# Bias rows of a hybrid attention kernel written to the token partitions out of SBUF, not by way of a table in memory outside

## The chip, the cores and the metric

The kernel runs on the 8 cores of one Trainium2 chip, all 8 with the same program and each with its own 32 of the 256 tokens. The metric is the device time of one execution in microseconds, that of the slowest core; lower is better.

## The reference, cut to what matters

One layer over 256 tokens of width 2048: three attentions side by side (a differential one with 8 heads, a sparse one with 16 heads in 4 groups, one over a memory of 256 tokens), merged by gates, projected and normalised, then a layer that picks 128 experts (8 heads of 16) for each token out of tables of 16384 rows. The change touches the relative position bias alone, which the differential and the sparse attention add to their scores:

```python
dist = qpos[:, None] - kpos[None, :]
bias = jnp.moveaxis(rel_tab[rel_bucket(dist)], -1, 0)
s = jnp.einsum('bhmqd,bhmkd->bhmqk', q_blk, kh).astype(jnp.float32) * scale + bias[:, None]
p = masked_softmax(s, dist >= 0)
```

For each of the 24 heads the bias is a function of the distance between query and key, so the rows of neighbouring queries are the same row, shifted by one.

## The kernel before

**Tiling.** All arithmetic is in 32-bit floats. A core has 32 tokens; work over its own tokens is laid over the 128 partitions as 4 bands of 32 tokens (`BANDS` = 4, `ROWS` = 32). The 24 heads lie as 4 bands times 6 quads (`QUADS` = 6): head 4q + j is in band j at quad q. Keys and values are computed by every core for all 256 tokens.

**The weight stream.** All weights come as 176 chunks of 1 MB (`STREAM`), in a fixed order, into a ring of 8 slots in SBUF. SP issues chunk n (L355) as soon as TensorE has used chunk n - 8 (`s_used`). "Heavy" chunks (keys and values) are multiplied as three products of a high and a low part: ACT copies the high part of a half chunk (`high(n)`, L400), POOL subtracts it to get the low part (L372), and PE multiplies (`heavy`, L657 and L660). In the first part of the program a heavy chunk comes after every three light ones, and ACT copies the keys of a heavy chunk out of PSUM with `key_copy(n)`.

**The bias.** PE multiplies the table with a one-hot matrix and gives a PSUM tile of 24 heads (partitions) x 288 values (`BIAS_W` = 256 + 32). ACT copies it to the SBUF tile `rows_sb` (24 partitions, one head in each) and stores it in memory outside as `bias_rows` (L439). After `high(4)` and `key_copy(3)` ACT waits for the store and issues four loads (L446), one for each band j: partition 32j + r, quad q gets the 256 values of head 4q + j from position r on. The result, `bias`, is 128 partitions x 6 quads x 256 values. VectorE waits for all four loads ahead of the first use, `dve.wait_ge(s_bias, 4 * 16)`, in the differential scores (L1048).

**The order around the change.** The ACT queue is written out by hand: the steps `high(n + 1)`, `key_copy(n)` for n = 4, then 5 to 10, then the copy of the queries `q_sb`, for which PE waits before the next group of heavy chunks (`pe.wait_ge(s_q, 1)`), then n = 11 to 13. In the profile's rows the copies made by `copy` all stand under L400, whatever calls it.

**After the stream.** The last chunks give the expert queries. POOL issues 64 indirect loads of expert rows, one row for each partition (L386), VectorE takes dot products (L1241), and PE mixes (L984); a normalisation and one store end the program.

Of the kernel before, what the change touches and what calls it, by code (L numbers as in the profile page):

```python
# [24 lines left out]
F32 = mybir.dt.float32  # L25
# [8 lines left out]
T = 256  # L34
TT = T // P
ROWS = T // CORES
BANDS = P // ROWS
# [10 lines left out]
HEADS = A_HEADS + B_HEADS  # L48
QUADS = HEADS // BANDS
BIAS_W = T + ROWS  # L50
# [74 lines left out]
def build(nc, x_t, packed, x_own, mem_t, stream, gate_lam, onehot_tab, keys_t, ln_params, band_id, u_tab, v_tab, out):  # L125
    ctx = ExitStack()
    with ctx:
        def sem(name):
            return ctx.enter_context(nc.semaphore(name))
# [11 lines left out]
        def cut(pieces, off, n, height):  # L141
            first, _, tensor = next(x for x in pieces if x[0] <= off and off + n <= x[1])
            return tensor[0:height, off - first:off - first + n]

        ps = ctx.enter_context(nc.psum_tensor("ps", [P, 8, 512], F32))
        bias_rows = nc.dram_tensor("bias_rows", [HEADS, BIAS_W], F32, kind="Internal")

        def at(off, n, height=P):
            return cut(parts, off, n, height)
# [34 lines left out]
        rows_sb = at(O_RAW + 1472, BIAS_W, HEADS)  # L184
# [10 lines left out]
        bias = at(O_BIAS, QUADS * T).rearrange("p (q k) -> p q k", q=QUADS)  # L195
# [48 lines left out]
        def scratch(n):  # L244
# [43 lines left out]
            "own_x_and_constants_landed", "gate_weights_and_lambda_landed", "bias_table_landed", "memory_landed",  # L288
            "late_constants_landed"))
        s_fill = sem("constants_filled")  # L290
        s_rows, s_rowc, s_rowd, s_bias = (sem(n) for n in (
            "bias_rows_ready", "bias_rows_copied", "bias_rows_stored", "bias_landed"))
        s_gl, s_gates = sem("gate_logits_ready"), sem("gates_ready")
        s_lam, s_lame = sem("lambda_sums_ready"), sem("lambda_exp_done")
        s_qm, s_qmt, s_qmtc, s_q, s_qt, s_qtc = (sem(n) for n in (
# [45 lines left out]
        def used_by(name, i):  # L341

            return SLOT[name, i] + 1
# [46 lines left out]
        def _(act):  # L390
# [8 lines left out]
            def copy(dst, src, **kw):  # L399
                return act.activation(dst, src, ACT.Copy, **kw)  # L400
# [5 lines left out]
            def high(n):  # L406

                slot = SLOT[HEAVY[n]] % RING
                act.wait_ge(s_ring[slot], 16 * (SLOT[HEAVY[n]] // RING + 1))
                for h in range(2):  # L410
                    part = slice(h * (HW // 2), (h + 1) * (HW // 2))

                    if n and h == 0:
                        act.wait_ge(s_half, n)
                    elif n:
                        act.wait_ge(s_used, used_by(*HEAVY[n - 1]))
                    copy(w_hi[:, part], ring[slot][:, part]).then_inc(s_hi, 1)

            def key_copy(n):
                name, i, dst = ("k_diff", n, k_diff) if n < 8 else ("k_nsa", n - 8, k_nsa)  # L420
                act.wait_ge(s_used, used_by(name, i))
                copy(dst[:, i, :], ps[:, 2 + n % 2, 0:T]).then_inc(s_kev, 1)
# [6 lines left out]
            for n in range(3):  # L429
                high(n + 1)  # L430
                key_copy(n)
# [3 lines left out]

            act.wait_ge(s_rows, 1)
            copy(rows_sb, ps[0:HEADS, 7, 0:BIAS_W]).then_inc(s_rowc, 1)
            act.wait_ge(s_rowc, 1)
            act.dma_start(bias_rows.ap(), rows_sb).then_inc(s_rowd, 16)  # L439
            act.wait_ge(s_gl, 1)  # L440
            act.activation(gates.rearrange("p b g -> p (b g)"), ps[:, 6, 0:12], ACT.Sigmoid).then_inc(s_gates, 1)
            high(4)
            key_copy(3)
            act.wait_ge(s_rowd, 16)
            for j in range(BANDS):
                act.dma_start(bias[ROWS * j:ROWS * (j + 1)],  # L446
                              bass.AP(bias_rows, j * BIAS_W, [[1, ROWS], [BANDS * BIAS_W, QUADS], [1, T]])
                              ).then_inc(s_bias, 16)
            act.wait_ge(s_lam, 1)
            act.activation(lam_tmp[:, 2:4], lam_tmp[:, 0:2], ACT.Exp).then_inc(s_lame, 1)  # L450
            high(5)
            key_copy(4)
            act.wait_ge(s_qmt, 1)
            copy(qt_mem.rearrange("p s r -> p (s r)"), ps[:, 5, 0:T]).then_inc(s_qmtc, 1)
            for n in range(5, 11):
                high(n + 1)
                key_copy(n)
            act.wait_ge(s_used, used_by("q", DC - 1))
            copy(q_sb, ps[:, 1, :], scale=A_DQK ** -0.5).then_inc(s_q, 1)
            for n in range(11, 14):  # L460
# [529 lines left out]
        def _(dve):  # L990
# [51 lines left out]
            dve.tensor_scalar(e_mem, e_mem, mem_sum, None, ALU.mult).then_inc(s_mp, 1)  # L1042


            dve.wait_ge(s_bias, 4 * 16)
            dve.wait_ge(s_ds, 1)
            for q in range(2):
                dve.tensor_tensor(e_diff[:, q], ps[:, 5:7, q * T:(q + 1) * T],  # L1048
# [308 lines left out]
```

## Time and profile before

| | us |
|---|---|
| median of 3 runs | 789.98 (789.46 to 791.2) |
| the profiled execution's own time | 788.92 |
| its span, slowest core (core 7) | 787.1 |
| spans of the 8 cores | 782.8 to 787.1 |
| busy PE / POOL / DVE / ACT, core 7 | 489.8 / 221.7 / 153.8 / 113.7 |
| bytes moved by the core's 16 DMA engines | 259.99 MB, mean 330 GB/s |

The span runs from the first to the last instruction of a core; the execution's own time has 1.8 us around it. The rows below are of core 7, the slowest. A DMA share of 1.00 in a window means that all 16 DMA engines had a packet under way all the time.

### The profile page before, as it was taken

Reading aid. Unit: us, or ns where it says so; the run is one execution under the profiler, and the core shown is the slowest. Engines: PE = TensorE matmul, PEld = TensorE weight load, DVE = VectorE, ACT = ScalarE, POOL = GpSimd, SP = SyncE. Lnnn points to the kernel's source line nnn. Section 1 sums busy time; section 2 is a strip of 40 time slices with the busy share of each in tenths; the row PEclk is TensorE's granted clock in tenths of the full one; section 3 lists DMA queues with packets and bytes.
Section 4 is the critical chain, followed back from the end, with each engine's and each line's share of the span. In section 5 each row is a group of like instructions: output and inputs, shape, how many; then the busy total and the mean of one; then the engine's idle time right before and its main releaser. Section 6 shows DMA issues by size and latency. Waiting matters only on the chain.

```text
span 787.1 us, 7481 instructions; the slowest of 8 cores (782.8 to 787.1 us)
## 1 busy us (share of the span) xinstructions
PE 489.8 (62%) x3279; PEld 258.0 (33%) x3279; DVE 153.8 (20%) x273; ACT 113.7 (14%) x186; POOL 221.7 (28%) x127
## 2 busy tenths in 40 slices
PE   0398759888969958977499578556640000166555
PEld 0177547667745634535265011002210000000000
DVE  1100000100001081100212000001249987500001
ACT  2113121213131132111333000001010000000000
POOL 0124243426242224222240000000065883322200
PEclk9998988999989988988799556556655555555555
DMA  8999999999999999999989999999999999999994
GB/s 266 341 341 341 321 327 341 336 341 342 330 345 337 343 331 341 337 341 336 332 276 343 339 347 344 324 344 345 341 318 334 345 343 341 336 337 341 341 328 177
DMA packets 36673, 259.99 MB, mean 330 GB/s; under 512 B 4063, under 2 KB 4892, under 8 KB 5404
## 3 DMA queue, kind: packets, MB, share of 16 engines
q1 hardware_dynamic: 25920, 187.57, 70.3%
q0 software_dynamic: 9216, 67.11, 25.0%
q10 hardware_dynamic: 1504, 4.82, 2.0%
q8 instruction: 26, 0.43, 0.2%
q14 instruction: 7, 0.06, 0.0%
HBM read 259.20 MB, written 0.29 MB: 330 GB/s over the span
## 4 chain that ended last, share of the span: by engine, by line
DMA 66%; PE 21%; POOL 6%; ACT 2%; DVE 2%; issue 1%; SPq 0%; POOLq 0%; ACTq 0%
DMA raw_ring<-in_stream 48%; DMA raw_ring<-in_v_tab,work 14%; PE ps L660 8%; PE ps L657 6%; DMA raw_ring<-in_u_tab,work 4%; POOL low_ring L372 4%; PE ps L619 3%; ACT high_weights L400 2%; POOL raw_ring L386 2%; PE ps L827 1%; PE ps L739 1%; POOL main L386 1%; PE ps L984 1%; DVE main L1241 1%; POOL work L386 1%
## 5 line engine op out<-in xcount | busy, mean ns | idle before, releaser
L372 POOL TENSOR_TENSOR low_ring<-raw_ring,high_weights 128x1024 fp32r<-128x1024 f32 x56 | 131.4, 2365 | 281.6 <-ACT high_weights L400 281.5
L619 PE MATMUL ps<-raw_ring,main 128*32 128x512 f32 x832 | 129.0, 725 | 39.3 <-DMA raw_ring<-in_stream 38.1
L660 PE MATMUL ps<-split_x,high_weights 128*128 128x256 f32 x512 | 110.1, 316 | 33.4 <-POOL low_ring L372 33.1
L984 PE MATMUL ps<-raw_ring,main 128*32 128x512 f32 x176 | 41.6, 1037 | 122.8 <-DVE main L1245 99.1
L660 PEld LDWEIGHTS ps<-split_x,high_weights 128*128 128x128 f32 x512 | 93.3, 223 | 47.1 <-issue 45.4
L400 ACT ACTIVATE high_weights<-raw_ring 128x1024 fp32r<-128x1024 f32 x56 | 56.4, 1051 | 270.5 <-DMA raw_ring<-in_stream 261.8
L660 PE MATMUL ps<-split_x,low_ring 128*128 128x256 f32 x256 | 79.7, 311 | 0.0
L657 PE MATMUL ps<-high_weights,split_x 128*128 128x512 f32 x192 | 60.6, 442 | 28.0 <-POOL low_ring L372 28.0
L386 POOL DMA_INDIRECT main<-in_u_tab,work x9 | 16.8, 1870 | 169.7 <-DVE work L1225 160.7
L619 PEld LDWEIGHTS ps<-raw_ring,main 128*32 128x32 f32 x832 | 21.6, 118 | 116.4 <-DMA raw_ring<-in_stream 81.7
L660 PEld LDWEIGHTS ps<-split_x,low_ring 128*128 128x128 f32 x256 | 57.0, 222 | 0.0
L984 PEld LDWEIGHTS ps<-raw_ring,main 128*32 128x32 f32 x176 | 4.4, 139 | 158.6 <-DVE main L1245 99.5
L657 PEld LDWEIGHTS ps<-high_weights,split_x 128*128 128x128 f32 x192 | 40.4, 216 | 42.7 <-issue 19.1
L400 ACT ACTIVATE main<-ps 128x256 f32<-128x256 f32 (+4 forms) x64 | 24.9, 420 | 120.1 <-PE ps L634 36.4
L1241 DVE CUSTOM_DVE_ANT_0 main<-raw_ring,main 128x2048 f32<-128x2048 f32 x17 | 39.0, 2292 | 7.6 <-DMA raw_ring<-in_u_tab,work 6.4
L386 POOL DMA_INDIRECT raw_ring<-in_v_tab,work x22 | 25.2, 1146 | 39.9 <-PE ps L984 28.4
L968 PE MATMUL ps<-raw_ring,main 128*32 128x256 f32 x256 | 24.6, 534 | 13.7 <-DMA raw_ring<-in_stream 13.7
L657 PE MATMUL ps<-low_ring,split_x 128*128 128x512 f32 x96 | 32.8, 426 | 0.0
L1167 DVE SCALAR_TENSOR_TENSOR main<-main,ps 128x512 f32<-128x512 f32 x2 | 1.4, 688 | 145.8 <-PE ps L984 96.6
L386 POOL DMA_INDIRECT raw_ring<-in_u_tab,work x17 | 27.6, 1622 | 4.6 <-issue 4.3
L676 PE MATMUL ps<-raw_ring,main 128*32 128x256 f32 x128 | 9.7, 444 | 25.9 <-DMA raw_ring<-in_stream 25.9
L582 ACT ACTIVATE main<-main 128x512 f32<-128x512 f32 x2 | 1.4, 724 | 147.1 <-DVE main L1170 147.1
(176 smaller groups left out, 360.8 us busy)
## 6 DMA issues: line engine op xcount, KB each, us to landing
raw_ring<-in_stream SPq DMA_DIRECT2D x176, 1024.0 KB, 19.8
work<-in_x_t SPq DMA_DIRECT2D x2, 1024.0 KB, 13.3
main<-in_mem_t ACTq DMA_DIRECT2D x1, 2048.0 KB, 18.8
main<-in_keys_t ACTq DMA_DIRECT2D x1, 1024.0 KB
main<-bias_rows ACTq DMA_DIRECT2D x4, 192.0 KB, 19.6
main<-in_packed SPq DMA_DIRECT2D x1, 631.0 KB, 19.9
main<-in_gate_lam ACTq DMA_DIRECT2D x1, 512.0 KB, 9.6
raw_ring<-in_v_tab,work POOLq DMA_INDIRECT x22, 38.0
```

The costliest lines, as they stand in the source:

```text
L372: pool.tensor_tensor(ring_lo[slot][:, part], ring[slot][:, part], w_hi[:, part].bitcast(F32), ALU.subtract).then_inc(s_split, 1)
L386: pool.indirect_dma_start(nest[m % NEST], None, table, bass.IndirectOffsetOnAxis(ap=pick_u[:, m % PICKS:m % PICKS + 1], axis=0)).then_inc( ...
L400: return act.activation(dst, src, ACT.Copy, **kw)
L619: last = pe.matmul(ps[ROWS * j:ROWS * (j + 1), bank, :], rows_t, w[:, BAND * j:BAND * (j + 1)], start=first, stop=final)
L657: last = pe.matmul(ps[:, 2 + t, :], x[:, 4 * (i % 4) + c, t * P:(t + 1) * P], w[:, c, :], start=first and i % 4 + c == 0, stop=final and i ...
L660: last = pe.matmul(ps[:, 2 + at_n % 2, 0:T], w[:, c, :], x[:, c, :], start=first and c == 0, stop=final and c == DC - 1)
L676: last = pe.matmul(ps[ROWS * j:ROWS * (j + 1), 4, 0:M_DH], xq[:, 2 * i + c, :], w[:, c, M_DH * j:M_DH * (j + 1)], start=i + c == 0, stop=i ...
L739: last = pe.matmul(ps[:, 4, 0:T], r_t[:, c, :], memt[:, c, :], start=c == 0, stop=c == DC - 1)
L827: last = pe.matmul(ps[ROWS * m:ROWS * (m + 1), 1, 0:M_DH], r_t[:, 2 * k + c, ROWS * m:ROWS * (m + 1)], w[:, c, M_DH * m:M_DH * (m + 1)], s ...
L968: last = pe.matmul(ps[ROWS * j:ROWS * (j + 1), 1 + h, 0:T], rows_of[:, c % 4, c // 4, :], w[:, k, T * j:T * (j + 1)], start=c == 0, stop=c ...
L984: last = pe.matmul(ps[ROWS * j:ROWS * (j + 1), 0, :], spread[:, m, :], nest[g % NEST][:, BAND * j:BAND * (j + 1)], start=m == 0, stop=m == ...
L1241: dve.tensor_tensor_reduce(dot_out, nest[m % NEST], x_rep, 1.0, 0.0, ALU.mult, ALU.add, hidden[:, m:m + 1]).then_inc(s_dot, 1)
```

## The change

The table in memory outside is gone, with its store, the wait for it and the four loads. In their place a function `shift_bias(q)` issues four transfers on ACT's queue, one for each band j: the source is the one partition of `rows_sb` that holds head 4q + j, read 32 times, each time one value further on; the destination is the 32 partitions of band j at quad q, 256 values in each. It is called in the loop over n = 5 to 10, after `key_copy(n)`, with q = n - 5: 6 calls, 24 transfers. ACT waits on its own copy of `rows_sb` at the place where the loads stood. VectorE waits for 24 transfers.

```diff
-        bias_rows = nc.dram_tensor("bias_rows", [HEADS, BIAS_W], F32, kind="Internal")
...
+            def shift_bias(q):
+                for j in range(BANDS):
+                    row = rows_sb[BANDS * q + j:BANDS * q + j + 1, :]
+                    act.dma_start(bias[ROWS * j:ROWS * (j + 1), q, :],
+                                  bass.AP(row.tensor, row.offset, [[row.ap[0][0], 1], [1, ROWS], [1, T]])
+                                  ).then_inc(s_bias, 16)
+
...
             copy(rows_sb, ps[0:HEADS, 7, 0:BIAS_W]).then_inc(s_rowc, 1)
-            act.wait_ge(s_rowc, 1)
-            act.dma_start(bias_rows.ap(), rows_sb).then_inc(s_rowd, 16)
             act.wait_ge(s_gl, 1)
             act.activation(gates.rearrange("p b g -> p (b g)"), ps[:, 6, 0:12], ACT.Sigmoid).then_inc(s_gates, 1)
             high(4)
             key_copy(3)
-            act.wait_ge(s_rowd, 16)
-            for j in range(BANDS):
-                act.dma_start(bias[ROWS * j:ROWS * (j + 1)],
-                              bass.AP(bias_rows, j * BIAS_W, [[1, ROWS], [BANDS * BIAS_W, QUADS], [1, T]])
-                              ).then_inc(s_bias, 16)
+            act.wait_ge(s_rowc, 1)
             act.wait_ge(s_lam, 1)
...
             for n in range(5, 11):
                 high(n + 1)
                 key_copy(n)
+                shift_bias(n - 5)
...
-            dve.wait_ge(s_bias, 4 * 16)
+            dve.wait_ge(s_bias, HEADS * 16)
             dve.wait_ge(s_ds, 1)
```

## Rows read from the trace of the kernel before

**Rows 1.** Page part 2: DMA share and rate in 40 slices of 19.7 us.
```profile
DMA  8999999999999999999989999999999999999994
GB/s 266 341 341 341 321 327 341 336 341 342 330 345 337 343 331 341 337 341 336 332 276 343 339 347 344 324 344 345 341 318 334 345 343 341 336 337 341 341 328 177
```
**Rows 2.** Windows: busy us (and instructions) of each engine, granted clock, DMA share, rate.
```profile
64.00:88.00 24.00, 20.36 (x285) 15.54 (x284) 0.00 (x0) 6.57 (x10) 7.43 (x4) 0.92 1.00 339
88.00:112.00 24.00, 20.29 (x146) 15.99 (x146) 0.66 (x2) 4.04 (x6) 7.28 (x4) 0.86 0.99 314
112.00:136.00 24.00, 19.35 (x140) 15.52 (x136) 1.38 (x2) 4.55 (x6) 9.39 (x4) 0.86 1.00 340
...
400.00:410.00 10.00, 9.96 (x95) 6.84 (x90) 2.96 (x10) 4.00 (x7) 5.25 (x3) 1.00 0.87 249
```
**Rows 3.** Page part 4 and the chain in order of time: start, length, what.
```profile
DMA 66%; PE 21%; POOL 6%; ACT 2%; DVE 2%; issue 1%; SPq 0%; POOLq 0%; ACTq 0%
...
160.44 15.54 DMA raw_ring<-in_stream
176.00 1.07 ACT high_weights L400
...
187.95 6.00 PE ps L660 x48
193.97 10.10 DMA raw_ring<-in_stream
```
**Rows 4.** DMA queues, 88 to 112 us: packets, MB, share; q1 SP's, q10 ACT's.
```profile
q1 hardware_dynamic: 921, 6.73, 84.7%
q10 hardware_dynamic: 830, 0.79, 14.4%
```
**Rows 5.** The same for 112 to 136 us.
```profile
q1 hardware_dynamic: 1120, 8.15, 100.0%
```
**Rows 6.** The same for 78 to 81 us, in which the store of the rows moves.
```profile
q10 hardware_dynamic: 36, 0.03, 3.0%
```
**Rows 7.** The same for 785 to 788 us, the store of the output alone.
```profile
q1 hardware_dynamic: 144, 0.26, 23.2%
```
**Rows 8.** Issues touching `bias_rows`: time on ACT's queue in ns, minimum/median/maximum; landing.
```profile
L446 ACTq DMA_DIRECT2D main<-bias_rows x4: 341/708/1880, 84.8 to 87.9; - x4
L439 ACTq DMA_DIRECT2D bias_rows<-main x1: 333/333/333, 74.5 to 74.5; - x1
...
DMA to landing us min/median/max: 10.8/19.6/25.3
```
**Rows 9.** Issues of the weight stream, line L355, the same columns, and issue to landing in us.
```profile
L355 SPq DMA_DIRECT2D raw_ring<-in_stream x176: 327/328/5785, 2.1 to 558.1; - x176
...
DMA to landing us min/median/max: 9.1/19.8/36.9
```
**Rows 10.** ACT's timeline: start, length, what, idle before and its releaser.
```profile
113.56 2.00 ACT L400 ACTIVATE high_weights<-raw_ring 128x1024 fp32r<-128x1024 f32 x2 [12.22 <-DMA raw_ring<-in_stream]
115.47 0.36 ACT L400 ACTIVATE main<-ps 128x256 f32<-128x256 f32 x1
125.81 2.01 ACT L400 ACTIVATE high_weights<-raw_ring 128x1024 fp32r<-128x1024 f32 x2 [9.98 <-DMA raw_ring<-in_stream]
...
177.91 0.85 ACT L400 ACTIVATE main<-ps 128x256 f32<-128x256 f32 x2
184.29 1.06 ACT L400 ACTIVATE high_weights<-raw_ring 128x1024 fp32r<-128x1024 f32 x1 [5.52 <-PE ps L660]
```
**Rows 11.** PE's timeline at the first heavy chunk that waits for the query copy.
```profile
179.62 0.47 PE L660 MATMUL ps<-split_x,high_weights 128*128 128x256 f32 x2 [2.54 <-POOL low_ring L372]
```
**Rows 12.** DVE's timeline at the first use of the bias.
```profile
276.32 0.69 DVE L1048 TENSOR_TENSOR main<-ps,main 128x512 f32<-128x512 f32 x1 [8.41 <-PE ps L749]
```

More of the change, by code:

```diff
@@ L290, in build @@
         s_fill = sem("constants_filled")
-        s_rows, s_rowc, s_rowd, s_bias = (sem(n) for n in (
-            "bias_rows_ready", "bias_rows_copied", "bias_rows_stored", "bias_landed"))
+        s_rows, s_rowc, s_bias = (sem(n) for n in ("bias_rows_ready", "bias_rows_copied", "bias_landed"))
         s_gl, s_gates = sem("gate_logits_ready"), sem("gates_ready")
```

## The prediction

> **What bounds the kernel now.** I read the slices of the page first. There the DMA engines are nine tenths busy or more in nearly every slice, mostly at 318 to 347 GB/s, from the first microseconds to the last expert row [rows 1]. The windows, which give the share in hundredths, say 0.99 to 1.00 around the place of the change [rows 2]: no DMA engine ever lacks a packet there. Then the chain that ended last: 66% of it is DMA, and where it passes through PE, POOL or ACT it always falls back to a wait for a chunk of the stream [rows 3]. Even in the one stretch where the share falls, 0.87 at 400 to 410 us [rows 2], the compute that bounds it was started by a chunk that landed, so a stream that is late by x before it makes everything after it late by x. So the currency of this kernel is time on the 16 DMA engines, and a change in the bias transfers counts by the stream packets that they keep from moving. I looked at compute only to see what can hide.
>
> Next, how the engines share that time between the stream (queue q1) and ACT's transfers (q10). In 88 to 112 us, where the four bias loads move, q1 has 6.73 MB in packets of 8 KB, that is 821 packets beside 16 completion packets per chunk, and q10 has 0.79 MB: 768 data packets of 1 KB, and some 62 completion packets [rows 4]. 821 beside 768: **an engine takes the two queues in turn, one packet of 8 KB, one of 1 KB.** With 768 / 16 that is 48 turns per engine. By the shares, a packet of 1 KB holds its engine for 0.144 x 24 us x 16 / 768 = 72 ns, and one of 8 KB for 0.847 x 24 x 16 / 821 = 396 ns [rows 4]. Without the loads 8.15 MB, or 995 packets, take 24 x 16 / 995 = 386 ns each [rows 5].
>
> **What is removed.** (1) The four loads. By share they cost 0.144 x 24 = 3.5 us [rows 4]; by the stream bytes that are missing against the window behind them, 8.15 - 6.73 = 1.42 MB at 340 GB/s, 4.2 us [rows 4, 5]. I take 3.8. (2) The store: 3.0% of 3 us, 0.1 us [rows 6]. (3) ACT's wait for it and the four issues: at 84.8 to 87.9 us, ahead of a copy that then waits some 10 us for a chunk (as in all steps of this loop [rows 10]), so nothing. Before: 3.9 us in all on the bound.
>
> **What is added: 24 transfers of 32 rows of 1 KB.** The bytes written are the same, 0.79 MB, and so are the data packets, 768 of 1 KB. The four loads had 32 rows of partitions as outer dimension and used all 16 engines (62 completion packets, 16 each); the store of 24 rows had 36 packets, so 12 engines with 2 rows each [rows 4, 6]. I read 32 rows as 16 engines with 2 packets each, so again 48 turns per engine, in six groups of four transfers, 8 turns each. The completion packets go from 64 to 384, small: 320 / 16 = 20 more per engine, about 0.2 us by an estimate of 10 ns each.
>
> What is new is the source. Each transfer reads one partition 32 times, and the four of a group read four neighbouring partitions (4q to 4q + 3), so all 16 engines draw on the same small part of SBUF at once. **No row of before shows this.** The nearest rows read SBUF with few engines on each partition: the output, 2 KB from each of 128 partitions, held an engine 0.232 x 3 us x 16 / 128 = 87 ns per packet [rows 7]; the store of the rows, 1.15 KB each, 0.030 x 3 x 16 / 24 = 60 ns [rows 6]. A packet has a fixed part, then; the part that goes with the bytes is between (87 - 60) / 0.875 = 31 ns and 87 / 2 = 44 ns for 1 KB. If a partition group gives out data no faster than one engine takes it, 16 packets of 1 KB need 16 x 31 = 0.50 us at least and 16 x 44 = 0.70 us at most. Alone with the stream a turn would be 386 + 60 = 0.45 us. The slower of the two sets the turn, so the turn is 0.50 to 0.70 us. In that time an engine moves one stream packet, worth 0.386 us without the bias. The cost is 48 x (0.50 - 0.386) = 5.5 us to 48 x (0.70 - 0.386) = 15.1 us. I take 38 ns for 1 KB, the middle of 31 and 44: the turn is 0.608 us and the cost 48 x 0.222 = 10.7 us.
>
> The Trainium skill, "SBUF — State Buffer", section "Door 1: The DMA port swizzle", speaks against this change: four neighbouring partitions lie behind one port, and a transfer confined to them was measured at 27.6 GB/s. An estimate from that page is 37 ns for 1 KB, a turn of 0.594 us, and a net of +6.3 us here; no run here shows it yet.
>
> **Where the bottom of this cost lies.** Reads from SBUF could be cheaper than those from memory outside with no contention at all. Then a packet costs 44 to 60 ns in place of 72 to 79 (3.8 us x 16 / 768), and the added cost is 2.1 to 2.9 us. That is a gain, and is the first rival.
>
> **ACT's queue.** An issue holds it for 0.33 us with 24 rows and with a chunk of 128 [rows 8, 9], and 0.34 to 1.88 us with 192 descriptors [rows 8]. Four issues are 1.3 us, with a bad one among them up to 3; six times that stands behind `key_copy(n)`, ahead of `high(n + 2)`, before which ACT idles 9.98 to 12.22 us for a chunk [rows 10]. Hidden; it would be on the path only if that idle time were gone. The last group is different: it stands ahead of the copy of `q_sb`, at about 178.4 us [rows 10], and PE's next heavy chunk, at 179.62, waits for that copy and for POOL [rows 11]. The copy moves to 178.3 + 1.3 + 0.5 = 180.1, so PE starts 0.5 us later, 2 us with slow issues. Four steps on the chain waits 10.10 us for a chunk [rows 3], which swallows that. Slots come back 0.5 to 2 us later to SP, while a chunk lands 19.8 us after its issue [rows 9], so some 6 chunks (1.05 MB at 340 GB/s is 3.1 us each) stand in the queue. Nothing.
>
> **VectorE's wait** for 24 transfers has the scores' matrix products and the rest of VectorE's work queued behind it. The last group is issued at about 180 us and lands by 200 even at the 19.6 us that the old loads took [rows 8]; the first use is at 276.32 us and waits for PE there [rows 12]. 76 us of slack.
>
> **The sum.** -3.8 - 0.1 + 10.7 + 0.2 = **+7.0 us**. Profiled execution: 788.92 + 7.0 = 795.9 (span 794.1). The median of the runs lies 1.1 above that execution, so 789.98 + 7.0 = **797.0**. From the bounds, 5.5 and 15.1 in place of 10.7: +1.8 to +11.4, 791.8 to 801.4.
>
> **The rivals.** (A) *Source without contention, not slower:* many engines read one partition at full rate and the trip to memory outside is saved. For it: the new source takes load off the memory, the store shows no packet out of line at 60 ns [rows 6], and nothing in this trace has 16 readers on one spot. Against: the engines' own rate, about 40 ns for 1 KB, is a plausible rate for the source too, and 16 of them ask at once. It gives 2.5 + 0.2 - 3.9 = -1.2 us, to -1.8 at 44 ns: 788.8, 788.2 at best, and it decides from the point where a bias packet costs less than about 76 ns. The Trainium skill, "DMA: Bandwidth & Descriptors", section "Why small descriptors are slow (HBM only)", says that transfers inside SBUF escape the penalty of small packets, which would help this rival; no row shows either. (B) *Engines held, the stream not moving meanwhile:* the 16 engines meet at the source in step, so that the time of the source comes on top of the stream: 48 x 0.608 = 29.2 - 3.7 = +25.5, 815.5. Against: each engine is at its own place in the stream. (C) *Absorbed:* the source is slow, but while it holds up the engines the memory recovers and the stream packets after it run faster. The packet of 8 KB stayed at 396 against 386 ns in the window with the loads though the total rate fell from 340 to 314 GB/s [rows 2, 4, 5], which speaks against it. Fully absorbed it ends near 0, 790.0. (D) That the change doesn't do what it says (fewer engines than 16 per transfer): with 8 engines on a group each takes 96 turns of 0.45 us; the other 8 run free, but a chunk is done when its slowest engine is, so the cost would be 96 x 0.06 = 5.8 - 3.7 = +2.1. It lies inside the range and goes with my forecast.
>
> **How the numbers follow.** Forecast with its bounds 0.56, A 0.26, B 0.08, C 0.10. What a measurement of this kernel can tell from no change is about 0.2%, 1.6 us. A lies across that border: 0.14 faster, 0.12 same. C is same. So faster 0.14, same 0.22, slower 0.64. The range is 788.3 to 802: it takes in the forecast's bounds, C and nearly all of A, and leaves out B, a little of A and what lies above 44 ns, some 0.15. The forecast's own range is 791.8 to 801.4.
>
> **What the profile after should show.** In six stretches of about 5 us behind `key_copy(5)` to `key_copy(10)` (from about 116 us on, every 12.5) q1 and q10 packets in equal number, a turn near 0.6 us, so q1 at 215 GB/s against 340, and a q10 packet of 1 KB at 0.2 us and above; 88 to 112 us back at 340. ACT's issues at 0.33 us each, no wait of VectorE on the bias. Rival A shows q10 packets under 76 ns and no dip below 300. If the dips are as deep as forecast and the end doesn't move, the premise that DMA time is the end's currency is wrong.

## The result, and the profile after

The changed kernel takes 787.79 us (median; 786.72 to 788.79) against 789.46 us (788.28 to 791.2) for the kernel before, 19 executions of each: ratio 0.9976, 95% interval 0.9967 to 0.9985. By the ratio that is **1.9 us faster**, 1.2 to 2.6. I had forecast 797.0, 7 us slower.

The profiled execution took 788.2 us, span 786.3 us on core 6. The slices of the page (DMA share, then rate), to hold against [rows 1]:

```profile
DMA  8999999999999999999989999999989999999995
GB/s 262 344 336 332 346 340 332 349 341 341 338 340 338 324 345 338 340 338 341 339 296 335 342 345 335 336 343 342 328 279 330 340 339 345 335 335 343 339 335 198
```

The dip of the fifth and sixth slices is gone (321 and 327 before, 346 and 340 now), and none has come where the new transfers are, 110 to 185 us. The windows (columns as in [rows 2]) say the same: 338 GB/s in 88 to 112 us, where there were 314, and 338 in 112 to 136 us, beside the new transfers, where there were 340.

```profile
88.00:112.00 24.00, 19.98 (x146) 15.15 (x146) 2.16 (x2) 5.48 (x9) 8.56 (x5) 0.88 1.00 338
112.00:136.00 24.00, 21.29 (x160) 15.72 (x160) 2.56 (x4) 2.58 (x5) 8.56 (x4) 0.93 1.00 338
```

The queues in 112 to 136 us, with two of the six groups of transfers (packets, MB, share), against [rows 4]:

```profile
q1 hardware_dynamic: 1078, 7.82, 95.7%
q10 hardware_dynamic: 384, 0.26, 3.4%
```

384 packets are 256 of data and 128 of completion, the small packets that report each engine's part of a transfer as done. A packet holds its engine as long as it is under way on it. With its share of the completions a packet of 1 KB held an engine for 0.034 x 24 x 16 / 256 = **51 ns**, where I had forecast 200 ns and more and the loads from outside had 72. Over all six groups, 110 to 186 us:

```profile
q1 hardware_dynamic: 3468, 25.27, 96.6%
q10 hardware_dynamic: 1152, 0.79, 3.2%
```

3.2% of 76 us is 2.4 us of DMA time, against 3.5 us for the four loads by the same measure (14.4% of 24 us [rows 4]). These shares alone, with 0.1 us for the store, make 1.2 us, the low end of the 1.2 to 2.6 that the change brought. There is no dip of 5 us and no held engine. The issues (time on ACT's queue in ns, landing in us):

```profile
L420 ACTq DMA_DIRECT2D main<-main x24: 509/612/712, 110.0 to 176.3; - x24
...
DMA to landing us min/median/max: 6.2/7.1/8.5
```

An issue takes 0.61 us, not 0.33. It is hidden all the same. The copy of the queries starts at 176.98 us, 0.27 us late behind the last issues, but PE's chunk at 178.07 us has waited 3.08 us for POOL, as in [rows 11]. VectorE's first use of the bias, at 275.36 us, has waited 8.40 us for PE, as in [rows 12].

### The profile page after: what moved, and what is told of

Same layout as the page of the kernel before. It is cut to its first block, busy times and chain, and to the rows that moved or that the text cites. A ratio compares the mean times of both kernels' runs of the same rounds, so it can differ in the third digit from the quotient of the medians.

```text
span 786.3 us, 7501 instructions; the slowest of 8 cores (781.2 to 786.3 us)
## 1 busy us (share of the span) xinstructions
PE 484.0 (62%) x3279; PEld 251.7 (32%) x3279; DVE 154.4 (20%) x273; ACT 113.7 (14%) x186; POOL 223.9 (28%) x127
## 4 chain that ended last, share of the span: by engine, by line
DMA 66%; PE 19%; POOL 7%; ACT 2%; DVE 2%; SPq 2%; issue 1%; POOLq 0%; ACTq 0%
DMA raw_ring<-in_stream 48%; DMA raw_ring<-in_v_tab,work 14%; PE ps L660 7%; PE ps L657 6%; DMA raw_ring<-in_u_tab,work 4%; POOL low_ring L370 4%; PE ps L619 3%; ACT high_weights L398 2%; POOL raw_ring L384 2%; SPq L353 1%; PE ps L827 1%; PE ps L739 1%; POOL main L384 1%; PE ps L984 1%; DVE main L1241 1%
## 5 line engine op out<-in xcount | busy, mean ns | idle before, releaser
L660 PE MATMUL ps<-split_x,high_weights 128*128 128x256 f32 x512 | 104.8, 306 | 39.5 <-POOL low_ring L370 39.5
L660 PEld LDWEIGHTS ps<-split_x,high_weights 128*128 128x128 f32 x512 | 88.9, 213 | 53.0 <-issue 50.8
L660 PE MATMUL ps<-split_x,low_ring 128*128 128x256 f32 x256 | 77.4, 302 | 0.0
L660 PEld LDWEIGHTS ps<-split_x,low_ring 128*128 128x128 f32 x256 | 54.3, 212 | 0.0
L384 POOL DMA_INDIRECT raw_ring<-in_v_tab,work x22 | 30.4, 1382 | 40.8 <-PE ps L984 29.6
L384 POOL DMA_INDIRECT raw_ring<-in_u_tab,work x17 | 25.6, 1505 | 6.6 <-issue 4.6
```

Source lines behind the costliest of these rows:

```text
L384: pool.indirect_dma_start(nest[m % NEST], None, table, bass.IndirectOffsetOnAxis(ap=pick_u[:, m % PICKS:m % PICKS + 1], axis=0)).then_inc( ...
L660: last = pe.matmul(ps[:, 2 + at_n % 2, 0:T], w[:, c, :], x[:, c, :], start=first and c == 0, stop=final and c == DC - 1)
```

## The experiments

Ratios are to the kernel before, measured beside each run, because its own median was 785.0 to 789.6 us in these series. "Over the changed kernel" is the difference to its 0.9976, put in microseconds. Letters like "theory R" are those of the expectations. The first four ask where the 1.9 us come from, the others why the source doesn't hold the engines.

**e1: only the source is undone.** The store and the table are back, the 24 transfers stay where they are and read from outside. Against the changed kernel, `shift_bias` differs in this line:

```diff
-                                  bass.AP(row.tensor, row.offset, [[row.ap[0][0], 1], [1, ROWS], [1, T]])
+                                  bass.AP(bias_rows, (BANDS * q + j) * BIAS_W, [[1, ROWS], [1, T]])
```

> The store to memory outside and its table are back, but the loads are 24 of 32 rows at the places where the change has its transfers, so that only the source differs from the changed kernel. Theory S (the source: a packet of 1 KB out of memory outside holds a DMA engine for some 75 ns, one out of SBUF for some 46): the gain is gone, 789.2 to 789.8, ratio to before 0.9995 to 1.0005, and q10 takes 4.5 to 5.5% of a window of 24 us with two groups, against 3.4% in the changed kernel. Theory P (place and splitting: six short groups disturb the stream less than one stretch of 22 us): the gain stays, 787.6 to 788.2, ratio 0.997 to 0.998.

Measured: ratio 1.0004 (0.9992 to 1.0017). The gain is gone, so it comes from the source and not from the place or the splitting. Its queues in 110 to 186 us:

```profile
q1 hardware_dynamic: 3369, 24.54, 93.7%
q10 hardware_dynamic: 1152, 0.79, 5.1%
```

5.1% is 3.9 us (4.5% and 4.9% on two other cores), where the same number of packets took 2.4 us out of SBUF. Cores 0, 6 and 7 of the changed kernel all have 3.2%. The Trainium skill, "DMA: Bandwidth & Descriptors", section "Why small descriptors are slow (HBM only)", says that transfers inside SBUF don't suffer the penalty of small packets. The 51 against 71 to 81 ns per packet here go the same way.

**e2: all 24 at the old place**, one behind the other after `key_copy(3)`.

```diff
             act.wait_ge(s_rowc, 1)
+            for q in range(QUADS):
+                shift_bias(q)
...
-                shift_bias(n - 5)
```

> The 24 transfers out of SBUF are issued one behind the other at the old place, after key_copy(3), so that 768 packets ask without a pause. Theory S: 787.6 to 788.2, as the changed kernel. Theory P: the gain is lost for the most part, 789. On how long they take: if one engine's rate is all that a group of partitions gives (36 to 38 ns for 1 KB) the 24 take 28 us; if only the turns between the queues count (48 of 0.43 us) 21 us; if ACT's issues set it (24 of 0.62 us) 15 to 18 us. If the engines were held at the source as I had forecast, the stream would fall under 300 GB/s in that stretch and the time would be 792 or more.

Measured: ratio 0.9972 (0.9962 to 0.9982), as the changed kernel: the place doesn't matter. The queues in its middle, 90 to 110 us:

```profile
q1 hardware_dynamic: 875, 6.37, 89.5%
q10 hardware_dynamic: 876, 0.60, 9.2%
```

875 packets beside 876: the two queues take turns, **and a completion packet takes a turn like any other**. That is 54.7 turns per engine in 20 us, 0.366 us each, where a turn is one packet of each queue. A transfer of 32 rows has three turns per engine (2 data, 1 completion), 1.10 us for 32 KB; 72 turns in all are 26 us, which is none of the three lengths expected. What it asks of its source is 0.60 MB in 20 us, 30 GB/s, and not the 37 GB/s (16 packets of 1 KB in a turn of 0.446 us) of my forecast.

**e3: the sources of a group are apart**, so that the four transfers of a group read four different groups of partitions.

```diff
-            def shift_bias(q):
+            def shift_bias(k):
                 for j in range(BANDS):
+                    q = (k + j) % QUADS
```

> The same 24 transfers at the same places, but the four of a group read partitions that are four or more apart (heads 4q + j with a different q for each j). Theory S: the same time as the changed kernel, 787.8. If four neighbouring sources set the length of a group (4.3 to 5.5 us in the changed kernel), a group takes 3.5 us and its transfers land 1 us sooner; if the turns and the issues set it, nothing changes.

Measured: ratio 0.9976 (0.9965 to 0.9987); landing 6.2 / 7.3 / 8.2 us, as before the edit. Four transfers in a row from one neighbourhood cost nothing that shows.

**e4: no transfers**, the bias tile is zero, so no bias is added to the scores.

```diff
+            pool.memset(bias, 0.0)
...
-                shift_bias(n - 5)
...
-            dve.wait_ge(s_bias, HEADS * 16)
+            dve.wait_ge(s_fill, 1)
```

> No bias transfer at all: POOL sets the bias tile to zero at the start and VectorE waits for that, so the scores have no bias added; everything else stays. It prices the transfers whole. Theory S with DMA time as the currency: the changed kernel pays 2.2 to 2.6 us for its transfers, so 785.2 to 785.6, ratio to before 0.9945 to 0.9955. If the stream absorbs such packets, it stays above 787, and the 1.9 us that the change brought have another cause than the packets' time.

Measured: ratio 0.9950 (0.9935 to 0.9966), 3.9 us under the kernel before (2.7 to 5.1) and 2.0 us under the changed one (0.6 to 3.5, from five executions). So time on the DMA engines is the currency, one to one as far as these intervals tell: 3.9 us for what I had put at 3.9, and 2.0 us for 2.4 us of packets.

**e5 and e6: is there a limit at the source at all?** Four added transfers of 32 rows of 8 KB (1.05 MB) behind the first group, into an idle tile; in e5 each reads one partition 32 times, in e6 each row has its own.

```diff
+                if n == 5:
+                    act.wait_ge(s_mem, 16)
+                    for j in range(BANDS):
+                        act.dma_start(at(O_RAW + 2048, HW)[ROWS * j:ROWS * (j + 1), :], one_row(j)).then_inc(s_probe, 16)
```

`one_row(j)` reads partition j with `[[row.ap[0][0], 1], [1, ROWS], [1, HW]]`; e6 reads `at(O_M1, DC * T)[ROWS * j:ROWS * (j + 1), 0:HW]`.

> The changed kernel with four added transfers behind its first group: each reads one partition (0 to 3) of the memory-token tile 32 times, 8 KB each time, and writes 32 partitions of an idle tile, 1.05 MB in all; nothing reads the result. All 16 engines draw on one partition, eight times as hard as the bias transfers do. Theory F (my forecast's premise: a partition or a group of four gives out no more than one engine's rate, about 27 GB/s): the four take 35 to 40 us. If the engines are held meanwhile, the stream falls to a fraction and the time is 815 to 825; if they are not held, the stream goes on at 330 GB/s and the time is that of e6. Theory N (no such limit): each packet of 8 KB takes about 0.31 us, the four are done within 15 us, and the time is that of e6, 790 to 791.

> The same four transfers, 8 KB rows, but each row is read from its own partition (32 partitions per transfer). Control for e5: 128 packets of 8 KB, 8 per engine at 0.31 us, hold every engine for 2.5 us, so 2.3 to 2.8 us slower than the changed kernel, about 0.2% over the kernel before or level with it (ratio 1.0000 to 1.0012), and the four are done within 15 us.

Measured: e5 1.0390 (1.0361 to 1.0419), e6 1.0042 (1.0029 to 1.0054). **The limit is real, and so is the holding**, as theory F with held engines has it. The queues of e5 in 118 to 152 us:

```profile
q10 hardware_dynamic: 160, 0.92, 91.9%
q1 hardware_dynamic: 160, 1.17, 8.2%
```

0.92 MB in 34 us is 27.1 GB/s for all 16 engines together, packets take turns (160 to 160), and while an engine stands at the source (0.919 x 34 x 16 / 112 = 4.5 us per packet; 0.92 MB are 112) its next stream packet waits. The window says what that does to the kernel, 62 GB/s at a DMA share of 1.00:

```profile
118.00:152.00 34.00, 3.84 (x32) 1.16 (x24) 1.38 (x2) 2.25 (x3) 1.11 (x1) 0.59 1.00 62
```

The Trainium skill, "SBUF — State Buffer", section "Door 1: The DMA port swizzle", gives 27.6 GB/s, measured for 1 MiB on partitions 0 to 3. The trace agrees, at 27.1. e6 cost 5.2 us over the changed kernel (0.66%, give or take 0.15) where I expected 2.3 to 2.8. In its transfers, 117 to 127 us, both kinds of packet are slow:

```profile
q1 hardware_dynamic: 189, 1.40, 58.9%
q10 hardware_dynamic: 188, 1.01, 43.1%
```

A packet of q10 took 0.431 x 10 x 16 / 123 = 560 ns (1.01 MB are 123 packets of 8 KB), not 310, and one of the stream 0.589 x 10 x 16 / 171 = 551 ns, not 386. Why both are slow stays open: each of these transfers reads and writes the same 32 partitions in packets of 8 KB, and no run here separates the two.

**e7 and e8: 1 KB packets, but more of them per completion.** Six added transfers of 128 rows of 1 KB: 768 packets like the change's own, 8 data to 1 completion. In e7 transfer q reads partition q alone, 128 times; in e8 each row is read from its own partition.

```diff
+            def probe(q):
+                row = at(O_M1, DC * T)
+                act.dma_start(at(O_RAW + 2048 + T * q, T), bass.AP(row.tensor, row[q:q + 1, :].offset, [[row.ap[0][0], 1], [1, P], [1, T]])).then_inc(s_probe, 16)
```

> The changed kernel with six added transfers behind its first group, each 128 rows of 1 KB read from one partition into an idle tile that nothing reads: 768 packets of 1 KB as in the bias transfers, but 8 data packets to one completion packet per engine, where the bias transfers have 2 to one. Theory R (one partition gives out 1 KB in 37 ns, all engines together, as 1.05 MB in 38 us in the run with rows of 8 KB; engines are held only by what is asked above that; the bias transfers ask just at that rate, as each turn of a completion packet also lets a stream packet through): 768 KB take 28.7 us, a packet holds its engine for some 200 ns, and the time is 9 to 10 us above the changed kernel, ratio to before 1.009 to 1.011. Theory Q (packets of 1 KB escape the limit whatever is asked): 20 to 22 us for all, 46 ns each, ratio 0.9995 to 1.001, as the control.

> Control for the run before: the same six transfers of 128 rows of 1 KB, each row from its own partition. Both theories: 46 ns per packet, 2.2 to 2.5 us above the changed kernel, ratio to before 1.0000 to 1.0010.

Measured: e7 1.0109 (1.0092 to 1.0126), as theory R has it; e8 0.9990 (0.9980 to 0.9999), under the 1.0000 to 1.0010 expected. Packets of 1 KB are no exception to the limit. The queues in 112 to 136 us, of e7 and then of e8:

```profile
q1 hardware_dynamic: 798, 5.81, 61.0%
q10 hardware_dynamic: 731, 0.63, 38.0%
```
```profile
q1 hardware_dynamic: 1097, 7.96, 89.8%
q10 hardware_dynamic: 1043, 0.91, 11.2%
```

0.63 MB in 24 us is again 26 GB/s, and a q10 packet holds its engine for 237 ns with its share of the completions (0.380 x 24 x 16 / 615; 0.63 MB are 615 packets of 1 KB) against 48 in e8.

**e9: the change's own form with 2 KB rows**, 16 added transfers, four behind each of the first four groups; as in the diff above with 32 rows and `[1, 2 * T]`.

> The changed kernel with 16 added transfers, four behind each of its first four groups, in the bias transfers' own form (32 rows out of one partition, 2 data packets and one completion packet per engine), but with rows of 2 KB. Theory R: 64 KB need 2.39 us at the source against some 1.2 us of turns, so the engines are held; 16 x (2.39 - 3 x 0.386) = 19.7 us above the changed kernel, ratio to before 1.021 to 1.024. Theory Q taken to 2 KB, no hold: 512 packets of 87 ns, 2.8 us above the changed kernel, ratio 1.0005 to 1.0020.

Measured: 1.0165 (1.0148 to 1.0182), 14.9 us over the changed kernel, not 19.7. The engines are held, but for less than the difference between source time and turns.

**e10 and e11: the same 768 packets of 1 KB** in 12 transfers of 64 rows (4 data to 1 completion) and in 24 of 32 rows (the change's form, 2 to 1), source partition q for all that write column q.

```diff
+                              bass.AP(row.tensor, row.offset, [[row.ap[0][0], 1], [1, ROWS], [1, T]])).then_inc(s_probe, 16)
```

> As e7, the same 768 added packets of 1 KB out of one partition at a time, in 12 transfers of 64 rows: 4 data packets to one completion packet per engine. Theory R: 64 KB need 2.39 us at the source, the five turns 5 x 0.386 + 4 x 0.046 = 2.11 us, so the engines are held for 0.28 us per transfer: 12 x 0.28 = 3.4 us and the packets' own 1.1 to 2.3 us above the changed kernel, ratio to before 1.0030 to 1.0055, mean hold of a packet 80 to 130 ns. Without any part of the completion turns in it, it would be as e7 (1.0109).

> The same 768 added packets once more, in 24 transfers of 32 rows, the change's own form: 2 data packets to one completion packet. Theory R: three turns of 0.386 and 2 x 0.046 are 1.25 us against 1.20 us at the source, so no hold: 46 to 55 ns per packet, 1.1 to 2.4 us above the changed kernel, ratio to before 0.9990 to 1.0008.

Measured: e10 1.0088 (1.0071 to 1.0105), e11 1.0076 (1.0059 to 1.0092). **Both miss**: by theory R e11 should not have been held at all. So the share of completion packets is at most a part of it (1.0109, 1.0088, 1.0076 with 8, 4 and 2 data packets to one) and not the reason. The way the hold comes and goes in e11 gave the next theory. Its q10 rows for 114 to 120, 124 to 136, 136 to 140 and 144 to 150 us, in this order:

```profile
q10 hardware_dynamic: 270, 0.18, 9.6%
```
```profile
q10 hardware_dynamic: 445, 0.30, 34.8%
```
```profile
q10 hardware_dynamic: 195, 0.13, 14.1%
```
```profile
q10 hardware_dynamic: 241, 0.16, 68.7%
```

At first a packet with its share of the completions holds its engine for 0.096 x 6 x 16 x 1.5 / 270 = 51 ns (two packets in three are data): nothing is held, though the source is asked for 0.18 MB in 6 us, 30 GB/s. By 120 us 298 of q10's packets have started, some six transfers of 48. Then it grows to 225 ns (0.348 x 12 x 16 x 1.5 / 445), at 0.30 MB in 12 us, 25 GB/s. From 136 us on it is down at 69 ns, and then it grows again. The 410 ns at 144 to 150 us are another case, because the stream has hardly a packet under way there, so the transfers take turn after turn:

```profile
q1 hardware_dynamic: 49, 0.34, 13.9%
```

By count, 20 transfers (4 of the change, 16 of mine) read partitions 0 to 3, and the 21st reads partition 4. They are 960 packets, and 906 of them start before 136 us. The moves from partition 0 to 1, 1 to 2 and 2 to 3, behind transfers 8, 12 and 16, fall into the held stretch and end nothing. e7's trace has the same step: its move from partition 3 to 4 comes behind 768 packets of q10 (4 x 48 and 4 x 144), of which 731 start before 136 us. Its q10 rows for 134 to 136 and 136 to 138 us:

```profile
q10 hardware_dynamic: 48, 0.05, 52.2%
```
```profile
q10 hardware_dynamic: 88, 0.07, 23.7%
```

That is 348 ns per packet of 1 KB, and then some 110 (0.07 MB are 68).

**e12: e11 with the source in another group of four each time**: partitions 0, 4, 8 to 28, and again.

```diff
+                first = BANDS * ((BANDS * q + s) % 8)
+                row = at(O_M1, DC * T)[first:first + 1, :]
```

> As e11, 24 added transfers of 32 rows of 1 KB out of one partition each, but each reads another group of four partitions than the one before (partitions 0, 4, 8 to 28, then again), where e11 stayed on partitions 0 to 3 for 16 transfers and on 4 and 5 for 8. Theory T (a group of four neighbouring partitions gives out some 27 GB/s; the engines ask ahead of need, so that a short backlog is hidden behind the stream packets, and they are held only once it has grown over several transfers from the same group; it is gone when the source moves to another group): no hold, 46 to 50 ns per packet, ratio to before 0.9990 to 1.0008, and q10 takes 7 to 9% of the window 112 to 136 us, against 23.0% in e11. If instead the number of transfers in a row is what counts, whatever they read, it is as e11, 1.0076.

Measured: 0.9997 (0.9987 to 1.0007) against 1.0076 in e11, with the same number, size, form, place and destination of the packets. Its q10 row for 112 to 136 us, and e11's:

```profile
q10 hardware_dynamic: 1066, 0.73, 9.5%
```
```profile
q10 hardware_dynamic: 906, 0.63, 23.0%
```

9.5% is a little above the 7 to 9% expected. So what counts is how long the engines draw on one group of four partitions, as theory T says. That they ask ahead, and hide a short backlog behind the stream packets, is what T says of the inside of an engine. The runs show the delay with which the hold begins, not the reading ahead itself. Only at the border between partitions 3 and 4 was a hold seen to fall.

## Why the prediction was wrong

**What bounds the kernel: right.** DMA time is the currency; e4, e5, e7 and e9 move the end the way that they give to the stream or take from it.

**What is removed: right.** 3.9 us; e4 measures 3.9 (2.7 to 5.1).

**Packet counts, 16 engines, ACT's queue, VectorE's wait: right in effect.** 1152 packets (768 + 384) as counted. An issue is 0.61 us, twice my 0.33, and still hidden.

**The limit of the source: right in size.** 31 to 44 ns for 1 KB was the range, 38 taken; 27.1 GB/s in e5 is 38. That a group of partitions gives just what one engine takes was a guess, and hitting 38 was luck in part.

**The step that failed** is "The slower of the two sets the turn, so the turn is 0.50 to 0.70 us", and with it the term of 10.7 us. It measured 2.0 us in time (e4), 2.4 us in packets. It had two faults.
- It left the completion packets out of the turns. It had counted them, 384, but only as 0.2 us of their own, while each lets one more stream packet through. With them the transfers ask for 30 GB/s (e2) and not 37, so the source falls behind by some 0.1 us per transfer (32 KB take 1.21 us at 27.1 GB/s, 1.10 us in turns), not by 0.32 (two turns of 0.608 less two of 0.446).
- It took the source's limit to hold the engines from the first packet. In e11 the hold begins only after some six transfers in a row from the same four partitions, and in e12 it never does. The change takes four from partitions 4q to 4q + 3 and then goes to the next four, even in e2 where no pause lies between the groups, and so each time it has moved on before the hold begins.

What stood in its place is rival A: a packet held for 51 ns, 788.8 forecast by it, ratio 0.9985, where 0.9976 was measured. A was given 0.26 and came true for another reason than it named: the source is not free of contention, the change is short enough to stay clear of it.

**Rival C was in part right.** I had thought little of it because a stream packet stayed at 396 ns with the loads. But when transfers out of SBUF take turns, it falls: 0.898 x 24 x 16 / 972 = 355 ns in e8 (7.96 MB are 972 packets), 330 ns in e7, where 386 is the rule [rows 5]. The likely reason is that less traffic from memory outside makes each stream packet shorter, which was not tested by itself. It gives back a part of any transfer that doesn't read from outside: e8's 768 packets cost 1.1 us (give or take 1.0) where 2.2 to 2.5 were expected. It can also be why the change brought 1.9 us where the packets' shares make 1.2, and a part of why e9 cost 14.9 us and not 19.7, where the late begin of the hold counts too.

**The range** reached down to 788.3, which is 1.7 us under the kernel before, and the result lies 0.5 us below that. It left out what is best for rival A. The kernel before itself measured 0.5 us less this time (789.46, not 789.98), so the miss is no larger than that drift.

## What to carry to other kernels

In a kernel bound by its DMA engines, price a small transfer by the time that its packets hold an engine: 51 ns for 1 KB out of SBUF, 71 to 81 out of memory outside, so tables that are re-read in small rows are worth keeping in SBUF. Replicating rows out of few partitions was free of holds in short runs (four transfers of 32 KB) that move on to another group of four partitions, and very dear when all engines stay in one group: 1.05 MB out of partitions 0 to 3 cost 27 us more than the same bytes out of 128 partitions. The size of the rows counts as well: four transfers of 2 KB rows behind four of 1 KB, out of the same group (e9), were held, and 16 of them cost 14.9 us. Before costing a limit as a wait, compare what is asked per second with what is given, completion packets counted as turns, and ask how long it is asked.

## What the runs showed of the hardware that was not expected

- A DMA engine that stands at a slow source doesn't go on with the other queue: in e5 the stream moved 1.17 MB in 34 us.
- A completion packet takes a full turn against the other queue (875 to 876 packets in e2).
- The hold at a source comes late, stays when the source moves within partitions 0 to 3, and falls when it moves from 3 to 4 (51, 225, 69 ns in e11; 348, 110 ns in e7), at 25 to 27 GB/s while it lasts.
- An issue of 32 rows of 1 KB from SBUF to SBUF occupies ACT's queue for 0.61 us; the same rows from memory outside took 0.48 us in e1 (median of 24), the store of 24 rows 0.33.
